# V and K units beside the A items, gates beside the B heads; a second half without GpSimd and with a float32 output projection

## The edit

Order: V and K units stand beside the five A items, Q 6, Q 7 and all gates beside the B items, with weight stream, places and splits reordered to match; for the A items ScalarE now takes the item's exponentials before the units' evictions. In front, the rests of the first ka/va weights go from GpSimd to VectorE, and the keys' products of k = 6 and 7 are issued one place earlier. Second half: the sum of both branches, the gains and scales ahead of the second norm, the rests of its result and the last two tiles of y go from GpSimd to VectorE. The output projection multiplies raw float32 weights by the float32 mix, so its eight tiles are not split, and `split_no` counts splits without them. The first four gate and up tiles are taken together, a pair of k at a time. Some tiles and cache loads change their place in SBUF or their order in the queue. The diff, cut to its core:

```diff
W_KA, W_VA, W_SPLIT = 2, 3, 4
-T_V, T_V_MORE, T_KEYS = 0, 8, 17
-T_QUERY = [2, 3, 4, 5, 6, 7, 19, 20]
-T_GATE = list(range(10, 17)) + list(range(21, 30))
+T_V, T_V_MORE, T_KEYS = 0, 8, 10
 T_BRANCH, T_OUT, T_GU, T_DOWN = 30, 38, 46, 90
-SPLIT_TILES = T_DOWN + FT * KT // 8
...
-    ([("V", 2)], [("G", 2)]),
-    ([("V", 3)], [("G", 3)]),
-    ([("V", 4)], [("G", 4)]),
-    ([("V", 5), ("G", 5)], [("V", 6)]),
-    ([("K", 0), ("G", 6)], [("K", 1)]),
-    ([("K", 2), ("Q", 6)], [("K", 3)]),
-    ([("K", 4), ("Q", 7)], [("K", 5)]),
-    ([("V", 7)], [("G", 7)]),
-    ([("V", 8), ("G", 8)], [("G", 9)]),
-    ([("G", 10)], [("G", 11)]),
-    ([("G", 12)], [("G", 13)]),
+    ([("V", 0), ("V", 1)], [("K", 0)]),
+    ([("V", 2), ("V", 3)], [("K", 1)]),
+    ([("V", 4), ("V", 5)], [("K", 2)]),
+    ([("V", 6), ("V", 7)], [("K", 3)]),
+    ([("V", 8), ("K", 4)], [("K", 5)]),
+    ([("Q", 6), ("Q", 7)], [("G", 0)]),
+    ([("G", 1)], [("G", 2)]),
+    ([("G", 3)], [("G", 4)]),
+    ([("G", 5)], [("G", 6)]),
+    ([("G", 7)], [("G", 8)]),
+    ([("G", 9)], [("G", 10)]),
+    ([("G", 11)], [("G", 12)]),
+    ([("G", 13)], []),
     ([("G", 14)], []),
     ([("G", 15)], []),
 ]
 UNITS = BEFORE + [u for parts in BESIDE for part in parts for u in part]
 OWN_UNITS = [u for u in UNITS if u[0] in "QG"]
-SPLITS = [2, 2, 2, 1, 1, 1, 1, 1, 1, 2, 2, 2, 2, 2, 1]
-FIRST_SPLITS = 10
+SPLITS = [1, 1, 1, 1, 2, 2, 2, 2, 2, 2, 2, 2, 2, 2, 2]
+FIRST_SPLITS = 11
...
     return before + (pieces(n) if piece is None else piece + 1)
 
 
+def split_no(i):
+
+    return i if i < T_OUT else i - KT
+
+
 def w_place(i):
 
-    if i < 10:
-        return i % 8
-    return 2 + (i - 10) % 6 if i < 29 else (0, 1, 3, 4, 5, 6, 7, 2)[(i - 29) % 8]
+    i = split_no(i)
+    return i % 8 if i < 16 else (2, 0, 1, 3, 4, 5, 6, 7)[i % 8]
...
                     done.then_inc(o_16, 1)
 
             for n in range(N_ITEMS + 2):
-                soft = n < N_ITEMS and ITEMS[n][0] in ("A", "As")
                 if n >= 2:
                     item_out(n - 2)
-                if n < N_ITEMS and not soft:
+                if n < N_ITEMS:
                     item(n)
                 first, second = BESIDE[n] if n < len(BESIDE) else ([], [])
                 for unit in first:
                     unit_out(*unit)
-                if soft:
-                    item(n)
                 if ("Q", 7) in first:
                     q_first(qb_hi[:, 2:4, :], range(6, 8), 2)
                 splits = SPLITS[n] if n < len(SPLITS) else 0
...
-            def m_first(j):
-                act.wait_ge(m_ready, j + 1)
-                act.activation(m16[:, 0, j, :], m32[:, j, :], ACT.Copy).then_inc(m_16, 1)
-
-            for j in range(KT):
-                if j < KT - 2:
-                    split_hi(w_next)
-                    w_next += 1
-                m_first(j)
-            for i in range(w_next, T_OUT + AHEAD):
-                split_hi(i)
+            while split_no(w_next) < T_OUT + AHEAD:
+                w_next = T_GU if w_next == T_OUT else w_next
+                split_hi(w_next)
+                w_next += 1
 
             def normed_out(e, norm, n):
 
                 act.wait_ge(*group_done(e))
-                act.activation(sq[:, n, :], part(e)[:, 0, :], ACT.Square, scale=DROP).then_inc(sq_done, 1)
-                act.activation(mixg[:, n, :], part(e)[:, 0, :], ACT.Copy, scale=gain_drop[:, norm // 2, n:n + 1]).then_inc(mixed, 1)
+                act.activation(sq[:, n, :], part(e)[:, 0, :], ACT.Square, scale=1.0 if norm == 1 else DROP).then_inc(sq_done, 1)
+                act.activation(mixg[:, n, :], part(e)[:, 0, :], ACT.Copy,
+                               scale=gain[:, 1, n:n + 1] if norm == 1 else gain_drop[:, 1, n:n + 1]).then_inc(mixed, 1)
 
             def norm_root(n):
                 act.wait_ge(ss_done, n + 1)
             for n in range(4):
                 act.wait_ge(x1_step, 2 * n + 2)
                 ks = slice(2 * n, 2 * n + 2)
                 act.activation(xn[:, 0, ks, :], x1g[:, ks, :], ACT.Copy).then_inc(h_16, 1)
...
                 last = pe.matmul(bank[3][0:H_A, n, :], table[:, :], onehot_sb[:, n * 512:(n + 1) * 512], start=True, stop=True)
             last.then_inc(rel_done, 1)
             early_keys(5)
+            early_keys(6)
 
             pe.wait_ge(sq_summed, KT - 1)
             pe.wait_ge(rel_copied, 1)
             for t in range(TILES):
                 last = pe.matmul(bank[3][:, 0, t:t + 1], square_sum[:, OFF[t]:OFF[t] + P], ones[:, 0:1], start=True, stop=True)
             last.then_inc(tok_summed, 1)
-            early_keys(6)
+            early_keys(7)
 
             pe.wait_ge(inverted, 1)
             pe.wait_ge(const_loaded, 32)
...
                         done.then_inc(ss_done, 1)
 
 
-            pe.wait_ge(gated, 16)
             for j in range(KT):
-                plain_tile(T_OUT + j, E_OUT + j, m16, wait_x=(lambda s: pe.wait_ge(m_16, s + 1)) if j == 0 else None,
-                           wait_rest=(lambda s: pe.wait_ge(m_split, s + 1)) if j == 0 else None)
+                e, place = E_OUT + j, raw_place(T_OUT + j)
+                free(e)
+                pe.wait_ge(w_loaded[place], 16 * raw_count(T_OUT + j))
+                for k in range(KT):
+                    if j == 0:
+                        pe.wait_ge(m_ready, k + 1)
+                    last = pe.matmul(acc(e), w_raw[place][:, k, :], m32[:, k, :], start=(k == 0), stop=(k == KT - 1))
+                last.then_inc(used, 1)
                 if j == 2:
                     pe.wait_ge(summed, KT)
                 if j >= 2:
                     norm_sums(0, lambda k: k + 1, [j - 2], 0, KT - 1)
             norm_sums(0, lambda k: k + 1, [KT - 2, KT - 1], 0, KT - 1)
 
-            for f in range(FT):
+            firsts = [(f, n) for f in range(2) for n in range(2)]
+            for f, n in firsts:
+                free(E_GU + f)
+                pe.wait_ge(w_lo_done, split_no(T_GU + 2 * f + n) + 1)
+            for ks in range(4):
+                pe.wait_ge(h_16, ks + 1)
+                for f, n in firsts:
+                    for k in range(2 * ks, 2 * ks + 2):
+                        for half in range(2):
+                            pe.matmul(acc(E_GU + f, n), w16[:, w_place(T_GU + 2 * f + n), half, k, :], xn[:, 0, k, :],
+                                      start=(k == 0 and half == 0 and n == 0), stop=False, skip_group_check=True)
+            for f, n in firsts:
+                for k in range(KT):
+                    pe.wait_ge(h_split, k // 2 + 1)
+                    last = pe.matmul(acc(E_GU + f, n), w16[:, w_place(T_GU + 2 * f + n), 0, k, :], xn[:, 1, k, :],
+                                     start=False, stop=(k == KT - 1), skip_group_check=True)
+                last.then_inc(used, 1)
+
+            for f in range(2, FT):
                 e = E_GU + f
                 free(e)
                 for n in range(2):
-                    own_tile(T_GU + 2 * f + n, xn, lambda s: s, lambda s: s == 0, lambda s: s == 7, lambda s: acc(e, n),
-                             wait_x=(lambda s: pe.wait_ge(h_16, s // 2 + 1)) if f == 0 and n == 0 else None,
-                             wait_rest=(lambda s: pe.wait_ge(h_split, s // 2 + 1)) if f == 0 and n == 0 else None)
-                if f == 1:
+                    own_tile(T_GU + 2 * f + n, xn, lambda s: s, lambda s: s == 0, lambda s: s == 7, lambda s: acc(e, n))
+                if f == 3:
                     norm_sums(1, lambda k: KT + 1, range(KT), 0, KT - 1)
...
                     if k >= 2:
                         add_squares(k - 1)
             add_squares(KT - 1)
+            for n in range(2):
+                dve.wait_ge(kva_hi, n + 1)
+                dve.tensor_tensor(w_lo[:, 2 + n, :, :], w_raw[2 + n][:, :, :], w_hi[:, 2 + n, :, :].bitcast(F32), ALU.subtract).then_inc(kva_lo, 1)
             split_lo(0)
...
                     splits -= 1
                 if soft:
                     softmax_end(n)
+                if n < 2:
+                    for c in range(3):
+                        k_rest(n, c)
+                if n == 2:
+                    q_rest(qb_lo[:, 0:2, :], qb_hi[:, 0:2, :], range(4, 6), 1)
+                if n == FIRST_B - 1:
+                    dve.memset(fail[:, :, 0:1], 1.0)
+                    dve.memset(fail_s[:, 0:1], 1.0).then_inc(edges, 1)
                 for u in second:
                     unit_rest(*u)
...
+                if n >= 8:
+                    if n == 8:
+                        dve.wait_ge(qz_ready, 4)
+                        dve.wait_ge(q_lo_done, 3)
+                    dve.scalar_tensor_tensor(xog[:, n - 8, :], own[:, n - 8, :], gain[:, 2, n - 8:n - 7], own_scale[:, :],
+                                             ALU.mult, ALU.mult).then_inc(xog_ready, 1)
...
                 need(dve, m_ready, j - 1)
                 e = E_BRANCH + j
                 dve.wait_ge(*group_done(e))
```

(131 more changed lines are left out.)

84 lines of the change are left out of this document (31 added, 53 removed).

## The computation

```python
def reference(...):
    h = rms_norm(x, norm_mix_pre)                     # 1024 prompt + 32 sample tokens, D_MODEL 1024
    qa, ka, va, qb, kb, vb, ga, gb = split(h @ w_in)  # 8 A heads (2 KV), 8 B heads, gates of 1024 each
    oa = swa(qa, ka, va, sink, rel_bias)              # branch A: window of 128, softmax with a sink
    ob = sb(qb, kb, vb)                               # branch B: stick-breaking over all visible keys
    mix = (sigmoid(ga) * (oa @ w_br_a) + sigmoid(gb) * (ob @ w_br_b)) @ w_out
    x = x + rms_norm(mix, norm_mix_post)
    gate, up = split(rms_norm(x, norm_ffn_pre) @ w_gate_up)   # D_FF 2816
    return x + rms_norm((silu(gate) * up) @ w_down, norm_ffn_post)
```

## The kernel as it stood

| | before |
| --- | --- |
| median of 3 runs | 395.65 us (395.06 to 396.87) |
| the profiled execution | 393.84 us; span of its slowest core 392.0 us |
| TensorE busy | 337.1 us, 86% of the span |
| VectorE busy | 268.8 us, 69% |
| ScalarE busy | 237.3 us, 61% |
| GpSimd busy | 46.8 us, 12% |
| moved by DMA | 70.60 MB, mean 180 GB/s |
| splits, VectorE's part (L1174) | x112, 140.6 us, 1280 ns each |
| splits, ScalarE's part (L539) | x112, 113.7 us, 1047 ns each |

### One profiled run, no edit

How to read it: one execution, slowest core, us unless ns; L and a number is a source line. 1 busy time by engine, 2 the same in 40 slices (tenths; PEclk the granted TensorE clock), 3 DMA queues, 4 the chain that set the end, 5 groups by cost and what they waited for, 6 DMA issues and landing times.

```text
span 392.0 us, 8889 instructions; the slowest of 8 cores (386.5 to 392.0 us)
## 1 busy us (share of the span) xinstructions
PE 337.1 (86%) x3807; PEld 300.0 (77%) x3807; DVE 268.8 (69%) x328; ACT 237.3 (61%) x384; POOL 46.8 (12%) x57
## 2 busy tenths in 40 slices
PE   1995999994977699999999989768089999998992
PEld 1974987793855578687788979668089999998991
DVE  2698399877444255246354686779698999999914
ACT  3795246673466844434265676487068888889820
POOL 0005000010111100000000000659720000000002
PEclk9996899999688969999998999989679999999997
DMA  6993328588333111006108999759728999999201
GB/s 158 312 318 101 123 56 74 109 297 254 104 127 107 55 55 53 3 4 200 74 2 215 315 334 346 226 193 283 273 104 240 302 324 341 338 321 304 102 2 55
DMA packets 21871, 70.60 MB, mean 180 GB/s; under 512 B 2656, under 2 KB 5248, under 8 KB 21832
## 3 DMA queue, kind: packets, MB, share of 16 engines
q1 hardware_dynamic: 21832, 70.03, 58.4%
HBM read 68.24 MB, written 1.79 MB: 179 GB/s over the span
## 4 chain that ended last, share of the span: by engine, by line
PE 56%; DVE 21%; ACT 10%; issue 6%; POOL 4%; DMA 2%; SPq 0%; ACTq 0%; DVEq 0%
DVE w L1174 11%; PE bank L915 11%; PE bank L960 8%; PE bank L894 6%; PE bank L918 6%; PE bank L969 6%; PE bank L1087 4%; PE bank L1028 4%; ACT w L539 3%; DVE square_sum L1200 2%; DMA x_raw<-in_x_list 2%; PE bank L883 2%; PE bank L1050 2%; PE bank L841 1%; ACT L674 1%
## 5 line engine op out<-in xcount | busy, mean ns | idle before, releaser
L1174 DVE SCALAR_TENSOR_TENSOR w<-w_raw,w 128x1024 f16<-128x1024 f32 x112 | 140.6, 1280 | 44.5 <-ACT w L539 44.4
L539 ACT ACTIVATE w<-w_raw 128x1024 f16<-128x1024 f32 x112 | 113.7, 1047 | 1.0 <-PE bank L918 1.0
L915 PE MATMUL bank<-xn,w 128*128 128x132 f16 x1080 | 76.1, 224 | 15.5 <-ACT xn L787 11.4
L915 PEld LDWEIGHTS bank<-xn,w 128*128 128x128 f16 x1080 | 67.2, 99 | 18.6 <-issue 15.2
L918 PE MATMUL bank<-xn,w 128*128 128x132 f16 x544 | 44.2, 224 | 0.0
L918 PEld LDWEIGHTS bank<-xn,w 128*128 128x128 f16 x544 | 35.5, 99 | 0.0
L960 PE MATMUL bank<-w,x 128*128 128x256 f16 (+1 forms) x216 | 30.5, 308 | 2.3 <-DVE w L1174 2.3
L960 PEld LDWEIGHTS bank<-w,x 128*128 128x128 f16 (+1 forms) x216 | 23.1, 110 | 9.7 <-issue 4.4
L1361 DVE TENSOR_TENSOR_SCAN fail<-fail 128x1024 f32<-128x1024 f32 x8 | 18.3, 2292 | 15.6 <-ACT fail L695 15.4
L894 PE MATMUL bank<-w,x 128*128 128x256 f16 (+1 forms) x216 | 25.4, 273 | 0.0
L915 PE MATMUL bank<-act,w 128*128 128x132 f16 x352 | 24.0, 220 | 1.4 <-DVE act L1469 1.4
(11 more groups left out here) (214 smaller groups left out, 556.3 us busy)
## 6 DMA issues: line engine op xcount, KB each, us to landing
w_raw<-in_w_stream SPq DMA_DIRECT2D x114, 512.0 KB, 8.3
x_raw<-in_x_list SPq DMA_DIRECT2D x8, 528.0 KB, 9.8
bias<-rel_scratch SPq DMA_DIRECT2D x1, 1024.0 KB, 18.4
out_kb<-k_near SPq DMA_DIRECT2D x1, 576.0 KB, 2.8
own<-in_x_own SPq DMA_DIRECT2D x1, 528.0 KB, 4.4
w_raw<-in_w_stream SPq DMA_DIRECT2D x4, 128.0 KB, 7.8
w_raw<-in_w_stream SPq DMA_DIRECT2D x2, 256.0 KB, 10.1
ckb<-in_cache_kb SPq DMA_DIRECT2D x1, 512.0 KB, 6.9
```

The source lines that it names most:

```text
L539: act.activation(w16[:, w_place(i), 0, :, :], w_raw[raw_place(i)][:, :, :], ACT.Copy, scale=W_LIFT).then_inc(w_hi_done, 1)
L915: pe.matmul(acc_of(s), w16[:, place, 0, s, :], x[:, m, k_of(s), :], start=first_of(s) and m == 0, stop=False)
L1174: dve.scalar_tensor_tensor(w16[:, w_place(i), 1, :, :], w_raw[raw_place(i)][:, :, :], W_LIFT, w16[:, w_place(i), 0, :, :], ALU.mult, ALU.s ...
```

## Measured

The kernel now needs 6.4% less time.

| | before | after |
| --- | --- | --- |
| median | 395.39 us, 4 runs (395.06 to 396.87) | 370.63 us, 4 runs (368.2 to 372.8) |
| ratio | 1 | 0.9361, 95% interval 0.9298 to 0.9424 |
| the profiled execution | 393.84 us | 372.14 us |
| spans of its 8 cores | 386.5 to 392.0 us | 362.8 to 370.2 us |

The kernel became 24.8 us faster. The page of after, of its slowest core (2): busy time, share of the span and instructions of each engine, then the share of the chain that ended last, and the costliest groups (busy us, mean ns, idle time before and its releaser).

What follows compares the result with a forecast made beforehand. It took TensorE's shortage of work around the A items and GpSimd's pace at the output projection's end as binding. Sum: 395.65 - 16 (A items) - 2 (front) - 11 (second half) + 1 (tail) = 367.6 us; predicted 367.5, range 358 to 380.

Steps and rivals of the forecast that it cites:

- Idle time and lower clock around the A items come back, 16 us: A items, 100 to 140 us: V and K units there win back TensorE's 8.4 us idle and 7.4 us clock loss.
- ScalarE's order and the table loads pace an A item: A items before: paced by the softmax chain and ScalarE's order, units before exponentials, a table load at each exp/sigmoid change.
- The front, 2 us: Ahead of the items: the keys' products move into a wait of TensorE, 2 us less.
- The stretch from the branch projections to gate and up, 11 us less: Second half: no waiting for GpSimd, eight splits fewer on each side, gap shrinks to about 4.5 us; net 11 us less.
- The price of the float32 projection, 14.7 us: Output projection: 64 float32 products cost 14.7 us instead of 11.1 us for 192 half-precision ones.
- The feed-forward part behind it stays as it is: The FFN behind the projections stays at 1.39 us a tile, TensorE and VectorE both full.
- The halves' gains add up: Whole kernel: the savings of both halves were summed as separate terms; the later control expected ratio 0.93 to 0.94.
- The tail gains 1 us: End of the kernel: the tail gains 1 us as VectorE does all of y; entered as + 1 in the sum.

Runs made afterwards that it cites:

- the first part alone: The changed kernel with the second half's edits taken back (new unit order, front, places, ScalarE's order kept): 405.35 us beside 410.51 us before, on the chip with all three.
- the second half alone: The kernel before with only the second half's edits (GpSimd relieved, float32 output projection, first four tiles together, later sums): 404.22 us beside 410.51 us before; ratio 0.985.

## Review

### Why the prediction was right, and which step of it was wrong

The forecast was 367.5 us (358 to 380), the measured time 370.6 us against 395.4 us. The main cause was named: V and K units beside the A items fill TensorE's idle time there. **What carries the 25 us is the new order of the units with its front.** With this part alone, the second half as before, seven cores at 0.95 to 0.96 of the clock took 366.6 to 370.5 us on a chip where five cores of the kernel before, at 0.94 to 0.95, took 387.6 to 390.2 us. From before to changed the A items (units and attention of branch A) grew from 48.6 to 53.5 us and the B items fell from 102.2 to 83.2 us, -14.1 us together.

- *Idle time and lower clock around the A items come back, 16 us.* Right in its mechanism: TensorE's busy time in the A items rose from 32.35 of 47.50 us at 0.89 of the clock to 52.51 of 53.50 us at 1.00. The term was 14.1 us. An A item takes 9.9 to 10.9 us, as forecast (about 11), but the B items took 7.4 to 11.0 us each and not 7.7: TensorE now waits 6.6 us in them for transposed attention weights (busy 76.65 of 83.20 us), and behind the longest wait, 3.50 us, its clock was 0.50 from 148 to 150 us, 0.94 over the stage. The order also saved 4.5 us in the projections (37.7 against 42.2 us with it alone), which the forecast did not have.
- *ScalarE's order and the table loads pace an A item.* This half of the reason was of no account once V and K stood there: with the old order and the exp and sigmoid tables switched to and fro again, ScalarE was busy 33.77 instead of 22.51 us in the A items and the stage took the same 54.20 us. Whether it paced the A items before the change was not tried.
- *The front, 2 us.* The term was under-sized: 5.6 us earlier to the first A scores. Undone alone, at 0.81 to 0.84 of the clock on both sides, it cost 2.8 us, and at 0.94 to 0.96 on both sides the changed front came 3.1 us earlier (84.1 against 87.2 us, on two chips); the rest came with the higher clock (1.00 against 0.96) and is not shown to have a cause in the edit.
- *The stretch from the branch projections to gate and up, 11 us less.* Nearly right: 42.2 to 32.6 us, 9.6 less. GpSimd was the main cause: with its work alone moved to VectorE the stretch took 35.3 us, 6.9 less, and 19 splits of VectorE took 22.6 instead of 27.1 us. That kernel gave nothing back behind it: from the branch projections to the end it took 143.4 to 144.2 us, the kernel before 151.7 to 152.1 us and the whole second half without the new order 144.3 to 146.8 us. So the float32 projection, the first four tiles taken together and the later sums win 2.7 us here and lose at least as much behind; the forecast counted nothing lost there. The price of the float32 projection, 14.7 us, was 16.0 us in the profile. The Trainium skill, "SBUF — State Buffer", section "SBUF: two separate sides", says that a GpSimd operation that reads SBUF and a VectorE operation with two inputs from SBUF share a port pair, and that whichever starts first holds it for its whole instruction. The traces agree in that both engines are slowed: GpSimd's product 1.32 against 0.46 us, VectorE's split 1476 against 1220 ns.
- *The feed-forward part behind it stays as it is.* **This step failed.** The argument had both TensorE and VectorE full at 1.39 us a tile, and so took an earlier start for an earlier end. But VectorE ends this part, and it starts relatively later: the sums of squares of the second norm stand behind the eighth tile, VectorE's reciprocal comes 13.6 instead of 12.2 us after TensorE's start of gate and up, and TensorE, done early, waits 4.03 us for VectorE before the third down tile, where it was 1.44 us. From gate and up to the end it takes 111.7 us against 109.5 us without the second half, on one core of each. In the medians of the two original traces the give-back is 4.5 us. It does not come from giving GpSimd's work to VectorE: with that alone this part took 108.1 to 108.9 us and the wait was 1.45 us. With the sums behind the fourth tile VectorE reached the reciprocal 5.6 us earlier after that start (10.1 against 15.7 us), but on a chip where TensorE had 0.81 of the clock and paced that part, so the total did not move, 379.5 us against 378.4 us with the sums late (and ScalarE's old order); that the place of the sums is the cause is argued from the timelines and not shown by a time.
- *The halves' gains add up.* They were taken as separate. At equal mean clock on one chip (0.88 to 0.90) the first part alone gave 17.0 us, the second half alone 6.2 us, both 17.6 us. That the sum came out within 3 us is in part luck, from misses that cancel: the front better than forecast by 3.6 us, the items, the stretch and the feed-forward part worse by 1.9, 1.4 and 4.5 us.
- *The tail gains 1 us.* From the last reciprocal to the end it took 7.0 us before and 6.3 us after, 0.7 us less. The sum has this term with the wrong sign, + 1: by its own terms the forecast is 365.6 us, not 367.6.

### What to carry to other kernels

Fill the stage in which the bottleneck engine starves with work from the stage in which it is full: a unit moved costs little where it fills idle time, and comes off the other stage (here +4.9 and -19.0 us). A shorter stretch ahead of a stage that another engine paces is worth only what that engine's own start gains, so look for the wait that ends its start (here, as far as the timelines go, a norm's sums queued behind products) and move it with the rest. Try the parts of a bundle one by one: here taking work off GpSimd was the whole net gain of one half, and the float32 projection beside it brought nothing. Before totals are compared across chips or cores, set the stages beside each other at equal granted clock.

### What the runs showed of the hardware

- Cores of one chip in one execution were granted different clocks for long stretches: in the first part's profile cores 0, 1, 6 and 7 went through the A items in 53.4 to 53.5 us at 1.00, cores 2 to 5 in 63.8 us at 0.81, the same instructions, a ratio of 0.84. The Trainium skill, "TensorE: Matmul & The Clock Gate", Part 1, tells of a peak-current limiter that takes a whole die to 13/16 of the clock. The value agrees, 13/16 = 0.8125; that it takes the whole die does not: cores 0 and 1 had 1.00 where 2 and 3 had 0.81. The cores went in pairs.
- A mean of 0.81 can be something else. In the kernel before, 100 to 120 us had it as a mean of stretches at 0.50 and at 1.00 (1.2 and 2.4 GHz) around TensorE's waits; in the new order alone, core 2, it was 0.81 all through. Two windows of the first, then two of the second:

```profile
102.00:104.00 2.00, 2.00 (x13) 1.28 (x12) 0.00 (x0) 1.99 (x3) 0.00 (x0) 0.50 0.39 158
106.00:108.00 2.00, 1.75 (x28) 1.56 (x26) 0.93 (x3) 1.97 (x3) 0.00 (x0) 1.00 0.66 215
```

```profile
100.00:102.00 2.00, 2.00 (x16) 1.55 (x15) 1.34 (x2) 0.47 (x1) 0.46 (x1) 0.81 0.07 27
120.00:122.00 2.00, 2.00 (x18) 1.64 (x17) 1.62 (x5) 0.44 (x2) 0.00 (x0) 0.81 0.59 104
```

- The lower level takes back a part of a denser order's gain. Where TensorE had that clock, the full A items took 63.8 us and the half-empty ones of the old order 51 to 52 us, 12 us more instead of 5. A and B items together took 149.0 to 149.6 us against 156.4 to 160.4 us on the same chip, some 10 us less instead of 14.1.
- Splits on VectorE and products on GpSimd slow each other: 19 splits took 27.1 us beside GpSimd and 22.6 us without it.
